# One core of Trainium2: the tail of each scan chunk moved into the next chunk, with GpSimd's differences between its products

## The chip, the cores and the metric

The kernel runs on one core of a Trainium2 chip. Its engines are TensorE (PE in the tables, and PEld for its weight loads), VectorE (DVE), ScalarE (ACT), GpSimd (POOL) and SyncE (SP, which issues most transfers). Each takes its instructions in program order and waits on semaphores that the others raise. The metric is the device time of one execution in microseconds (us), as the median of several runs; smaller is better.

## The reference

One layer of a model with three token mixers and a mixture of experts, all in fp32, on a prompt of 128 tokens and a sample of 2048 tokens. The part that matters here is two of the mixers, each run in both directions over the tokens:

```python
# _rwkv7, per token, 6 heads of 64, both directions
sa = jnp.einsum('dbhij,dbhj->dbhi', S, -kk_t)
S = S * w_t[..., None, :] + sa[..., None] * (kk_t * a_t)[..., None, :] + v_t[..., None] * k_t[..., None, :]
return S, jnp.einsum('dbhij,dbhj->dbhi', S, r_t)
# _gla, per chunk of tokens, 4 heads, both directions
att = jnp.einsum('dbthk,dbshk,dbtshk->dbhts', qc, kc, dec)
o = jnp.einsum('dbhts,dbshv->dbthv', att, vc) + jnp.einsum('dbthk,dbhkv->dbthv', qc * jnp.exp(b), S)
S = S * jnp.exp(bl)[..., None] + jnp.einsum('dbshk,dbshv->dbhkv', kc * jnp.exp(bl[:, :, None] - b), vc)
```

Around them stand a projection of the tokens, a third mixer, an output product, the routed experts and a final norm. The change leaves those alone.

## The kernel before

The program is a row of stages. The one that is touched is `stage_scans` (its tiles are called `scn_...`). It takes the 2176 tokens in 34 chunks of 64 (`NCH` = T / C), two directions at a time: `g` is the direction (0 forward, 1 backward), and most functions are called for `g` 0 and 1. Each engine has its own list of calls for one chunk (`chunk(c)` under `@block.tensor`, `@block.scalar`, `@block.vector`, `@block.gpsimd`), and `each_step` calls it 34 times. So the order of the work is written out by hand, once for each engine; nothing plans it.

What one chunk does, in the names that TensorE, ScalarE and VectorE share:

- The correction of the first mixer needs the inverse of a triangular 64x64 matrix per head. It is found by doubling, in `NL` = 5 levels. In level `l` TensorE makes `joined(c, l)` (tiles LM and T into bank `pY`), VectorE adds the identity (tile Ys, also called `joined` there), TensorE makes `grown(c, l)` (Ys and U into bank `pYU`), VectorE transposes that into T (`turned`), and ScalarE copies it into U (`grown`). ScalarE's copy waits for VectorE's transpose of the same bank (`t_step`), except in the last level.
- `values_seen`, `read_out`, `state_seen`, `keys_by_token` and `strict` are products of the chunk's records (tile plain) with each other and with the state S. `read_out` and `keys_by_token` have 64 rows and 128 columns of weights.
- `corrected` (tiles X and U) gives the corrections, which ScalarE copies into tile SV (`sa_done`); `state_grown` (SV and BK) gives the step of the state, which VectorE adds into S (`s_done`); `old_state_out` and `chunk_out` (SV and RK) give the two parts of the output. `state_grown` and `chunk_out` have 128 rows and 64 columns.
- The second mixer: GpSimd makes `differences` of sums of logarithms (tile D), ScalarE takes `magnitudes` and `decays` (tile F), GpSimd multiplies keys and queries with them (`decayed`: kh, qe, KF, QF). TensorE makes `attention`, which VectorE masks and sums (`attention_masked`, `attention_summed`), then `gla_added` and `gla_output`; ScalarE copies the output into tile gO (`go_done`), and VectorE updates the state gS (`gla_state`, `gs_done`).

Results live in eight banks of PSUM, and many of them share a bank: `g1` is banks 4 and 6, `g2` banks 5 and 7, and `read_out` writes banks 4 and 5. That is why `read_out` waits for `gs_done`, `o_done` and `go_done` of the chunk before it. In the program of before, everything of a chunk is done within the chunk's list: after `grown(c, 5)` come `corrected`, `gla_output`, `old_state_out`, `state_grown`, `chunk_out` and the rest.

SP loads the records three chunks ahead (`NB` = 3), once `freed` sees the states and outputs of the old chunk done, and stores the outputs.

A matrix product of the program stands in the trace as two matmul rows and two weight-load rows, so "x24" in a row of the timeline is 12 products.

## Time and profile before

| | |
|---|---|
| Median of 3 runs | 3583.4 us (3581.79 to 3586.96) |
| The profiled execution | 3593.62 us, its span 3591.9 us |
| TensorE busy over the span | 3171.3 us (88%), mean granted clock 0.944 |
| VectorE, ScalarE, GpSimd busy | 2275.4 us, 1611.8 us, 840.6 us |
| The scans | first `joined` at 985.5 us, last matmuls at about 1824 us |

The span is the time from the first to the last instruction of one profiled execution; that execution took 10.2 us more than the median. A time "at 1411" below is in microseconds from the start of this span. The granted clock is 1.0 at TensorE's upper level (2.4 GHz) and 0.5 at its lower one (1.2 GHz).

### The profile page before, as it was taken

What the parts mean: (1) busy time and instruction counts of PE and PEld (TensorE: products, weight loads), DVE (VectorE), ACT (ScalarE), POOL (GpSimd) and SP (SyncE); (2) the same over time, 40 slices, a digit from 0 to 9 for tenths busy, and PEclk for the clock granted to TensorE, in tenths of its full rate; (3) what the DMA queues carried; (4) which work ended last, traced back from release to release, by engine and by line L of the source; (5) the groups of instructions that cost most, each with busy time, mean ns of one, the idle gap of its engine ahead of it and who ended that gap; (6) DMA issues with size and microseconds to landing.
All of it is one profiled execution on the core that took longest, in us unless ns stands there. A gap on an engine that the chain in (4) does not pass through costs nothing. (4 is left out here: it accounts for less than half of the span.)

```text
span 3591.9 us, 91692 instructions
## 1 busy us (share of the span) xinstructions
PE 3171.3 (88%) x37497; PEld 2899.1 (81%) x37497; DVE 2275.4 (63%) x4488; ACT 1611.8 (45%) x2909; POOL 840.6 (23%) x1189
## 2 busy tenths in 40 slices
PE   4899979999599999999959981799999999999992
PEld 1887867767499889999957760799999999999992
DVE  2575548995467777777768768455555555555553
ACT  1412756665444444444446640344444444444442
POOL 0200000000165655666622200111211111121000
PEclk7999989999799999999979985899999999999996
DMA  4464335665644544444356632556666655666646
GB/s 177 110 208 154 98 92 189 207 190 164 179 103 97 125 128 103 101 96 96 85 136 190 188 105 94 171 184 188 191 207 187 188 184 185 188 203 192 187 150 217
DMA packets 582979, 560.14 MB, mean 156 GB/s; under 512 B 211408, under 2 KB 527120, under 8 KB 581692
## 3 DMA queue, kind: packets, MB, share of 16 engines
q1 hardware_dynamic: 552496, 467.21, 43.8%
q0 software_dynamic: 30160, 88.35, 8.9%
q8 instruction: 236, 3.87, 0.5%
q14 instruction: 87, 0.71, 0.1%
HBM read 418.20 MB, written 137.23 MB: 155 GB/s over the span
## 5 line engine op out<-in xcount | busy, mean ns | idle before, releaser
L3253 DVE TENSOR_TENSOR exp_wlo<-exp_raw,exp_whi 128x2048 fp32r<-128x2048 f32 x192 | 439.9, 2292 | 361.8 <-ACT exp_whi L3208 354.2
L3208 ACT CAST exp_whi<-exp_raw 128x2048 fp32r<-128x2048 f32 x189 | 360.0, 1905 | 75.2 <-DMA exp_raw<-in_w_up 75.2
L986 PE MATMUL mix_acc<-proj_hThi,mix_wlo 128*128 128x448 f32 (+3 forms) x920 | 357.0, 388 | 14.0 <-DVE mix_wlo L1354 14.0
L986 PE MATMUL mix_acc<-proj_hTlo,mix_whi 128*128 128x448 f32 (+3 forms) x920 | 334.8, 364 | 0.0
L986 PE MATMUL mix_acc<-proj_hThi,mix_whi 128*128 128x448 f32 (+3 forms) x920 | 334.5, 364 | 0.0
L3137 PE MATMUL moe_o<-moe_hidhi,exp_wlo 128*128 128x272 f32 x1024 | 306.2, 299 | 0.0
L3137 PE MATMUL moe_g<-moe_xThi,exp_wlo 128*128 128x272 f32 x1024 | 299.7, 293 | 1.0 <-DVE moe_xTlo L3257 1.0
L3124 POOL DMA_INDIRECT y<-moe_yo,exp_sel x32 | 51.3, 1603 | 1051.3 <-DVE moe_yo L3267 1046.4
L3137 PE MATMUL moe_g<-moe_xThi,exp_whi 128*128 128x272 f32 x1024 | 296.9, 290 | 0.0
L3137 PE MATMUL moe_u<-moe_xThi,exp_wlo 128*128 128x272 f32 x1024 | 296.6, 290 | 0.0
L3137 PE MATMUL moe_o<-moe_hidhi,exp_whi 128*128 128x272 f32 x1024 | 296.6, 290 | 0.0
L3137 PE MATMUL moe_u<-moe_xThi,exp_whi 128*128 128x272 f32 x1024 | 296.4, 289 | 0.0
L3137 PE MATMUL moe_g<-moe_xTlo,exp_whi 128*128 128x272 f32 x1024 | 295.6, 289 | 0.0
L3137 PE MATMUL moe_u<-moe_xTlo,exp_whi 128*128 128x272 f32 x1024 | 295.0, 288 | 0.0
L3137 PE MATMUL moe_o<-moe_hidlo,exp_whi 128*128 128x272 f32 x1024 | 294.5, 288 | 0.0
L1941 ACT COPY scn_U<-scn_b 128x192 f32<-128x192 f32 x340 | 106.4, 318 | 280.1 <-DVE scn_T L2251 204.8
L957 POOL DMA_DIRECT2D proj<-mix_out x115 | 62.5, 544 | 715.7 <-ACT mix_out L1126 715.7
L986 PEld LDWEIGHTS mix_acc<-proj_hThi,mix_wlo 128*128 128x128 f32 (+1 forms) x920 | 172.2, 187 | 59.4 <-issue 42.5
L3137 PEld LDWEIGHTS moe_g<-moe_xThi,exp_wlo 128*128 128x128 f32 x1024 | 193.5, 189 | 2.0 <-DVE moe_xTlo L3257 1.4
L3137 PEld LDWEIGHTS moe_o<-moe_hidhi,exp_wlo 128*128 128x128 f32 x1024 | 192.9, 188 | 1.8
L3137 PEld LDWEIGHTS moe_g<-moe_xTlo,exp_whi 128*128 128x128 f32 x1024 | 193.8, 189 | 0.0
L3137 PEld LDWEIGHTS moe_g<-moe_xThi,exp_whi 128*128 128x128 f32 x1024 | 193.3, 189 | 0.0
(369 smaller groups left out, 8556.2 us busy)
## 6 DMA issues: line engine op xcount, KB each, us to landing
exp_raw<-in_w_gate SPq DMA_DIRECT2D x64, 1024.0 KB, 5.3
exp_raw<-in_w_up SPq DMA_DIRECT2D x64, 1024.0 KB, 5.2
exp_raw<-in_w_down SPq DMA_DIRECT2D x64, 1024.0 KB, 5.3
scn_plain<-rec SPq DMA_DIRECT2D x68, 384.0 KB, 3.6
rec<-mix_arena SPq DMA_DIRECT2D x24, 896.0 KB, 4.3
proj<-mix_out POOLq DMA_DIRECT2D x88, 224.0 KB, 2.3
scn_grc<-grec SPq DMA_DIRECT2D x136, 128.0 KB, 3.9
mix_arena<-in_w_ada SPq DMA_DIRECT2D x12, 1024.0 KB, 6.5
```

The lines of the kernel that those rows point to most:

```text
L957: pool.dma_start(proj[c0:c0 + width, t0:t0 + tn], out[n % OUTS][0:width, 0:tn]).then_inc(out_stored[n % OUTS], 16)
L986: mm = pe.matmul(acc[n % ACCS][0:width, 0:tn], wt[:, k, 0:width], hT[hp][:, k, t0:t0 + tn], start=k == 0 and i == 0, stop=k == KD - 1 and ...
L1941: act.copy(Ui[c % 2][g][:, :, :], v3(pYU[g])).then_inc(u_step[g], 1)
L3124: pool.indirect_dma_start(out=y, out_offset=bass.IndirectOffsetOnAxis(ap=row(e, b, n), axis=0), in_=yo[0:n, b, :], in_offset=None, compute ...
L3137: mm = pe.matmul(ps[:, 0:N_SLOT], w[b][wp][:, k, tile * P:(tile + 1) * P], x[xp][:, k, :], start=k == 0 and i == 0, stop=k == KD - 1 and i ...
L3208: act.copy(w[k % RING][0][:, :, :], raw[k % RAW][:, :, :]).then_inc(hi_done[k % RING], 1)
L3253: dve.tensor_tensor(w[k % RING][1][:, :, :], raw[k % RAW][:, :, :], w[k % RING][0][:, :, :], ALU.subtract).then_inc(lo_done[k % RING], 1)
```

## The change

The lists of `stage_scans` are written anew. `each_step` now makes 35 steps; step `c` does the chunk's own work (`own`) and, among it, what the chunk before left over (`tail`): `gla_added`, `corrected`, `gla_output`, `chunk_out`, `state_grown` and `gla_state` of chunk `c - 1`. To have room for both, the results move in PSUM: `pSA` and `pS` go to banks 5 and 7 (`g2`), `pO` to banks 4 and 6 (`g1`), behind the columns that the second mixer uses.

`old_state_out` and ScalarE's and VectorE's work on its tile Old are gone: `chunk_out` adds both parts of the output in PSUM, a pair of 64x64 products and a pair of 128x64 products by turns, and ScalarE copies the sum out. `read_out` and `keys_by_token` are cut into 64x64 products, twice as many. SV holds value rows and corrections crosswise, so SP loads its value half with two transfers and not one. On GpSimd, `decayed` is cut in two (`levels_decayed` with KF and QF, `ends_decayed` with kh and qe), and `differences(0, c + 1)` stands between the two parts of direction 0. ScalarE takes the magnitudes of direction 1 after level 5 of the chunk and its decays at the start of the next one.

```diff
@@ -1729,14 +1730,14 @@
...
         pY, pYU = [bank[g][:, 0:HW] for g in range(G)], [bank[2 + g][:, 0:HW] for g in range(G)]
-        pSA, pS, pO = [[pY[g], pYU[g]] for g in range(G)], pY, pYU
...
         g1, g2 = [bank[4], bank[6]], [bank[5], bank[7]]
-        pOld = [g1[g][:, HW:2 * HW] for g in range(G)]
+        pO = [g1[g][:, HW:2 * HW] for g in range(G)]
+        pSA = pS = [g2[g][:, HW:2 * HW] for g in range(G)]
...
         def each_step(chunk):
-            for c in range(NCH):
-                chunk(c)
+
+            for c in range(NCH + 1):
+                chunk(c, c < NCH, c > 0)
...
-                        sp.dma_start(SV[u][HIGH, g, :, :, :].rearrange("t j h v -> t (j h v)"), v_rows[rows, :]).then_inc(rec_in[u], 16)
                         for h in range(2):
+                            sp.dma_start(SV[u][HALVES[1 - h], g, :, h, :], v_rows[rows, :].rearrange("t (j h v) -> h t j v", h=2, j=UN)[h]).then_inc(rec_in[u], 16)
...
-                def decayed(g, c):
+                def levels_decayed(g, c):
+
...
                     pool.wait_ge(expd[g], c + 1)
+                    pool.wait_ge(att_b[g], c)
+                    pool.tensor_tensor(KF[g][:, :, :, :], k.unsqueeze(1).to_broadcast([P, LEVELS, GN, C]), f[:, 0:LEVELS, :, :], ALU.mult).then_inc(kf_done[g], 1)
+                    pool.tensor_tensor(QF[g][:, :, :, :], q.unsqueeze(1).to_broadcast([P, LEVELS, GN, C]), f[:, 0:LEVELS, :, :], ALU.mult).then_inc(qf_done[g], 1)
+
+                def ends_decayed(g, c):
...
                     pool.wait_ge(go_mm[g], c)
                     pool.tensor_tensor(kh[g][:, :, :], k, f[:, LEVELS + 1, :, :], ALU.mult)
                     pool.tensor_tensor(qe[g][:, :, :], q, f[:, LEVELS, :, :], ALU.mult).then_inc(qk_done[g], 1)
-                    pool.tensor_tensor(KF[g][:, :, :, :], k.unsqueeze(1).to_broadcast([P, LEVELS, GN, C]), f[:, 0:LEVELS, :, :], ALU.mult).then_inc(kf_done[g], 1)
-                    pool.tensor_tensor(QF[g][:, :, :, :], q.unsqueeze(1).to_broadcast([P, LEVELS, GN, C]), f[:, 0:LEVELS, :, :], ALU.mult).then_inc(qf_done[g], 1)
...
-                def chunk(c):
-                    decayed(0, c)
+                def chunk(c, own, tail):
+                    if not own:
+                        return
+                    levels_decayed(0, c)
+                    if c + 1 < NCH:
+                        differences(0, c + 1)
+                    ends_decayed(0, c)
                     faded(0, c)
                     faded(1, c)
-                    if c + 1 < NCH:
-                        differences(0, c + 1)
-                    decayed(1, c)
+                    levels_decayed(1, c)
+                    ends_decayed(1, c)
                     if c + 1 < NCH:
                         differences(1, c + 1)
...
+                def corrected(c):
                     for g in range(G):
-                        act.wait_ge(sa_mm[g], n)
-                        for h in range(2):
-                            last = act.copy(SV[c % NB][LOW, g, :, h, :], v3(pSA[g][h][LOW, :]))
+                        act.wait_ge(sa_mm[g], c + 1)
+                        for h, p in enumerate(HALVES):
+                            last = act.copy(SV[c % NB][p, g, :, h, :], v3(pSA[g])[p])
                         last.then_inc(sa_done[g], 1)
...
+
+                def chunk_out(g, c):
+                    u = c % 2
+                    act.wait_ge(o_mm[g], c + 1)
+                    if c >= 2:
+                        act.wait_ge(o_out[g][u], 32 * (c // 2))
+                    act.copy(Os[g][u][:, :, :], v3(pO[g])).then_inc(o_done[g], 1)
...
+                def gla_out(g, c):
+                    u = c % 2
+                    act.wait_ge(go_mm[g], c + 1)
+                    act.wait_ge(s_done[g], c + 1)
+                    if c >= 2:
+                        act.wait_ge(go_out[g][u], 32 * (c // 2))
+                    act.copy(gOs[g][u][:, :, :], g2[g][:, 0:GN * GLA_DV].rearrange("p (j x) -> p j x", j=GN)).then_inc(go_done[g], 1)
+
+                def chunk(c, own, tail):
+                    more = c + 1 < NCH
+                    if tail:
+                        corrected(c - 1)
+                    if own:
+                        if c:
+                            decays(1, c)
+                        grown(c, 1)
+                    if tail:
+                        chunk_out(0, c - 1)
+                        chunk_out(1, c - 1)
+                    if own:
+                        grown(c, 2)
+                    if tail:
+                        gla_out(0, c - 1)
+                        gla_out(1, c - 1)
+                    if own:
+                        if more:
+                            magnitudes(0, c + 1)
+                        grown(c, 3)
...
@@ -2031,10 +2071,12 @@
                     u = c % NB
                     pe.wait_ge(gs_done[0], c)
                     pe.wait_ge(o_done[0], c)
+                    pe.wait_ge(s_done[0], c)
                     pe.wait_ge(go_done[0], c)
                     for x, j in units(g):
                         for h, p in enumerate(HALVES):
-                            mm = pe.matmul(cols(pRK[g][h], x, C), plain[u][p, j, 2 * C:4 * C], plain[u][p, j, C:2 * C], start=True, stop=True)
+                            for half, keys in ((HALVES[h], slice(2 * C, 3 * C)), (HALVES[1 - h], slice(3 * C, 4 * C))):
+                                mm = pe.matmul(cols(pRK[g][h], x, C)[half], plain[u][p, j, keys], plain[u][p, j, C:2 * C], start=True, stop=True)
                     if g:
                         mm.then_inc(rk_mm, 1)
...
                 def corrected(g, c):
                     pe.wait_ge(x_done[g], c + 1)
                     pe.wait_ge(u_step[g], NL * (c + 1))
+                    pe.wait_ge(masked[g], c + 1)
                     for x in range(UN):
-                        for h, p in enumerate(HALVES):
-                            mm = pe.matmul(cols(pSA[g][h], x, C)[LOW], Ui[c % 2][g][p, x, :], Xs[g][p, x, :], start=True, stop=True)
+                        mm = heads(cols(pSA[g], x, C), Ui[c % 2][g][:, x, :], Xs[g][:, x, :])
...
-                def old_state_out(g, c):
+                def chunk_out(g, c):
+
                     u, S = c % NB, Ss[segment(c)]
+                    pe.wait_ge(rk_done[g], c + 1)
+                    pe.wait_ge(sa_done[g], c + 1)
                     pe.wait_ge(masked[g], c + 1)
                     for x, j in units(g):
-                        mm = heads(cols(pOld[g], x, C), plain[u][:, j, C:2 * C], S[g][:, x, :])
-                    mm.then_inc(old_mm[g], 1)
-
-                def chunk_out(g, c):
-                    u = c % NB
-                    pe.wait_ge(rk_done[g], c + 1)
-                    for x in range(UN):
+                        out = cols(pO[g], x, C)
+                        heads(out, plain[u][:, j, C:2 * C], S[g][:, x, :], stop=False)
                         for h, p in enumerate(HALVES):
-                            mm = pe.matmul(cols(pO[g], x, C)[p], RK[g][:, x, h, :], SV[u][:, g, x, h, :], start=True, stop=True)
+                            mm = pe.matmul(out[p], RK[g][:, x, h, :], SV[u][:, g, x, h, :], start=False, stop=True)
                     mm.then_inc(o_mm[g], 1)
...
+                def chunk(c, own, tail):
+                    if own:
+                        joined(c, 1)
+                    if tail:
+                        for g in range(G):
+                            gla_added(g, c - 1)
+                        for g in range(G):
+                            corrected(g, c - 1)
+                    if own:
+                        grown(c, 1)
+                    if tail:
+                        gla_output(0, c - 1)
+                        chunk_out(0, c - 1)
+                        state_grown(0, c - 1)
+                    if own:
+                        joined(c, 2)
+                    if tail:
+                        gla_output(1, c - 1)
+                        chunk_out(1, c - 1)
+                        state_grown(1, c - 1)
+                    if own:
+                        grown(c, 2)
+                        if c in (NCH_CTX - 1, NCH_CTX):
+                            states_turned(c)
+                        read_out(0, c)
+                        read_out(1, c)
+                        joined(c, 3)
+                        values_seen(c)
+                        if c + 1 < NCH:
+                            strict(c + 1)
+                        grown(c, 3)
...
+                    if own:
+                        joined(c, 1)
+                    if tail:
+                        attention_summed(1, c - 1)
+                    if own:
+                        turned(c, 1)
+                    if tail:
+                        state_grown(0, c - 1)
+                    if own:
+                        joined(c, 2)
+                    if tail:
+                        state_grown(1, c - 1)
+                        gla_state(0, c - 1)
+                        gla_state(1, c - 1)
+                    if own:
+                        turned(c, 2)
+                        if c in (NCH_CTX - 1, NCH_CTX):
+                            states_turned(c)
+                        read_out(0, c)
+                        read_out(1, c)
+                        joined(c, 3)
+                        values_seen(0, c)
+                        values_seen(1, c)
```

TensorE, at the end of a chunk before (SV and RK are `chunk_out`, SV and BK `state_grown`, S and plain `old_state_out`; the first number of a tile's name is the direction):

```order
L1996 MATMUL scn_b6<-scn_S11,scn_plain2 64x64 x6
L2101 MATMUL scn_b0<-scn_SV2,scn_BK0 64x64 x6
L2101 MATMUL scn_b1<-scn_SV2,scn_BK1 64x64 x6
L2116 MATMUL scn_b2<-scn_SV2,scn_RK0 64x64 x6
L2116 MATMUL scn_b3<-scn_SV2,scn_RK1 64x64 x6
```

TensorE in the changed kernel, `chunk_out` and `state_grown` of direction 1, then `grown(c, 2)` and the start of `read_out`:

```order
L2035 MATMUL scn_b6<-scn_S11,scn_plain1 64x64 x2
L2153 MATMUL scn_b6<-scn_SV1,scn_RK1 64x64 x2
L2035 MATMUL scn_b6<-scn_S11,scn_plain1 64x64 x2
L2153 MATMUL scn_b6<-scn_SV1,scn_RK1 64x64 x2
L2035 MATMUL scn_b6<-scn_S11,scn_plain1 64x64 x2
L2153 MATMUL scn_b6<-scn_SV1,scn_RK1 64x64 x2
L2140 MATMUL scn_b7<-scn_SV1,scn_BK1 64x64 x6
L2035 MATMUL scn_b2<-scn_U01,scn_Ys0 64x64 x6
L2035 MATMUL scn_b3<-scn_U11,scn_Ys1 64x64 x6
L2079 MATMUL scn_b4<-scn_plain2 64x64 x2
L2079 MATMUL scn_b5<-scn_plain2 64x64 x2
```

The 128-row products stood in one piece of 24; now they stand in pieces of two, with 64-row products between them, and only `grown(c, 2)` stands between `state_grown` of direction 1 and `read_out`.

VectorE in the changed kernel, from the first `turned` of a chunk to its second `joined` and on to `turned(c, 2)`:

```order
L2293 STREAM_TRANSPOSE scn_T11<-scn_b3 128x192
L2341 SCALAR_TENSOR_TENSOR scn_S01<-scn_b5,scn_total,scn_Sd0 128x64 x3
L2288 TENSOR_TENSOR scn_Ys0<-scn_b0,scn_con 128x192
L2288 TENSOR_TENSOR scn_Ys1<-scn_b1,scn_con 128x192
L2341 SCALAR_TENSOR_TENSOR scn_S11<-scn_b7,scn_total,scn_Sd1 128x64 x3
L2331 SCALAR_TENSOR_TENSOR scn_gS01<-scn_gS01,scn_F00,scn_b4 128x96 x2
L2331 SCALAR_TENSOR_TENSOR scn_gS11<-scn_gS11,scn_F10,scn_b6 128x96 x2
L2293 STREAM_TRANSPOSE scn_T01<-scn_b2 128x192
L2293 STREAM_TRANSPOSE scn_T11<-scn_b3 128x192
```

The updates of both states, which stood at the end of a chunk, now stand ahead of the transposes of level 2.

ScalarE in the changed kernel, from the output copies (tile O) on:

```order
L1982 COPY scn_O01<-scn_b4 128x192
L1982 COPY scn_O11<-scn_b6 128x192
L1955 COPY scn_U00<-scn_b2 128x192
L1955 COPY scn_U10<-scn_b3 128x192
L1990 COPY scn_gO01<-scn_b5 128x192
L1990 COPY scn_gO11<-scn_b7 128x192
```

The copies into gO, which closed a chunk, now stand behind the two copies into U of level 2.

## Rows read from the trace of the kernel before

**Rows 1.** Busy time of each engine over one chunk, 1411.36 to 1435.36.

```profile
core 0: us, PE busy (x) PEld busy (x) DVE busy (x) ACT busy (x) POOL busy (x), PEclk, DMA share, GB/s
1411.36:1435.36 24.00, 22.99 (x656) 22.08 (x657) 18.54 (x53) 11.42 (x33) 15.03 (x24) 1.00 0.43 102
```

**Rows 2.** Timeline of TensorE over that chunk: start, busy us, [idle before <-releaser].

```profile
1412.76 0.54 PE L1996 MATMUL scn_b<-scn_S,scn_plain 64*64 64x64 f32 x12
1413.23 0.92 PE L2101 MATMUL scn_b<-scn_SV,scn_BK 128*64 128x64 f32 x24
1413.98 0.87 PE L2116 MATMUL scn_b<-scn_SV,scn_RK 128*64 128x64 f32 x24
1414.78 0.55 PE L1996 MATMUL scn_b<-scn_gv,scn_kT 64*64 64x96 f32 x8
...
1416.63 0.92 PE L1996 MATMUL scn_b<-scn_plain 64*64 64x64 f32 x24
1417.47 0.89 PE L2037 MATMUL scn_b<-scn_plain 64*128 64x64 f32 x12
...
1420.70 0.28 PE L1996 MATMUL scn_b<-scn_S,scn_plain 64*64 64x64 f32 x4
...
1422.10 0.87 PE L1996 MATMUL scn_b<-scn_U,scn_Ys 64*64 64x64 f32 x24
1422.89 1.56 PE L2048 MATMUL scn_b<-scn_con,scn_plain 64*128 64x64 f32 x24
1424.38 0.92 PE L1996 MATMUL scn_b<-scn_plain 64*64 64x64 f32 x24
1425.13 0.87 PE L1996 MATMUL scn_b<-scn_T,scn_LM 64*64 64x64 f32 x24
1425.83 0.63 PE L1996 MATMUL scn_b<-scn_con,scn_kh 64*64 64x64 f32 x16
...
1428.63 0.87 PE L1996 MATMUL scn_b<-scn_T,scn_LM 64*64 64x64 f32 x24
1430.43 0.92 PE L1996 MATMUL scn_b<-scn_U,scn_Ys 64*64 64x64 f32 x24 [0.94 <-DVE scn_Ys L2246]
...
1434.31 0.98 PE L1996 MATMUL scn_b<-scn_U,scn_Ys 64*64 64x64 f32 x24
1435.36 0.90 PE L2092 MATMUL scn_b<-scn_X,scn_U 64*64 64x64 f32 x21
```

**Rows 3.** Timeline of VectorE in the same chunk.

```profile
1413.85 1.24 DVE L2306 SCALAR_TENSOR_TENSOR scn_S<-scn_b,scn_total,scn_Sd 128x64 f32<-128x64 f32 x6
...
1415.54 1.04 DVE L2288 SCALAR_TENSOR_TENSOR scn_gS<-scn_gS,scn_F,scn_b 128x96 f32<-128x96 f32 x4
...
1422.66 0.73 DVE L2251 STREAM_TRANSPOSE scn_T<-scn_b 128x192 f32<-128x192 f32 x2 [0.92 <-PE scn_b L1996]
...
1431.70 0.32 DVE L2237 TENSOR_TENSOR scn_U<-scn_LM,scn_con 128x192 f32<-128x192 f32 x1
...
1432.35 0.65 DVE L2267 TENSOR_TENSOR scn_AM<-scn_b,scn_gcon 128x512 f32<-128x512 f32 x1
...
1433.39 0.69 DVE L2246 TENSOR_TENSOR scn_Ys<-scn_b,scn_con 128x192 f32<-128x192 f32 x2
...
1435.25 0.68 DVE L2267 TENSOR_TENSOR scn_AM<-scn_b,scn_gcon 128x512 f32<-128x512 f32 x1
```

**Rows 4.** Timeline of ScalarE in the same chunk.

```profile
1423.08 0.67 ACT L1941 COPY scn_U<-scn_b 128x192 f32<-128x192 f32 x2 [0.23 <-DVE scn_T L2251]
```

**Rows 5.** Transfers of the records on SP's queue: KB each, median us to landing.

```profile
scn_grc<-grec SPq DMA_DIRECT2D x136, 128.0 KB, 3.9
```

**Rows 6.** Two stalls of TensorE, in its timeline.

```profile
1234.25 0.39 PE L1996 MATMUL scn_b<-scn_U,scn_Ys 64*64 64x64 f32 x7 [2.04 <-issue]
...
1922.27 0.47 PE L2583 MATMUL out_o<-out_wohi,out_mlo 128*128 128x512 f32 x1 [1.97 <-DVE out_y L2721]
```

**Rows 7.** Busy time by stretch, behind the first stall and around the second.

```profile
1235.40:1238.80 3.40, 3.40 (x56) 3.28 (x58) 0.00 (x0) 1.51 (x7) 1.23 (x3) 0.50 0.02 5
1918.00:1928.00 10.00, 8.04 (x44) 6.57 (x44) 7.62 (x19) 7.93 (x14) 2.25 (x3) 1.00 0.76 179
```

More of the change, by code:

```diff
@@ L1709, in stage_scans @@
         RK, BK = ([st.sb(f"{x}{g}", [P, UN, 2, C]) for g in range(G)] for x in ("RK", "BK"))
-        Old = [st.sb(f"Old{g}", [P, UN, C]) for g in range(G)]
         Os = [[st.sb(f"O{g}{u}", [P, UN, C]) for u in range(2)] for g in range(G)]
@@ L1941, in grown, with found, keys_by_token @@
                         act.copy(Ui[c % 2][g][:, :, :], v3(pYU[g])).then_inc(u_step[g], 1)
-                def chunk(c):
-                    n, u, more = c + 1, c % 2, c + 1 < NCH
-                    grown(c, 1)
-                    if more:
-                        magnitudes(0, c + 1)
-                    act.wait_ge(x_mm, n)
+                def found(c):
+                    act.wait_ge(x_mm, c + 1)
                     for g in range(G):
                         act.copy(Xs[g][:, :, :], v3(pX[g])).then_inc(x_done[g], 1)
-                    grown(c, 2)
-                    act.wait_ge(bk_mm, n)
+                def keys_by_token(c):
+                    act.wait_ge(bk_mm, c + 1)
                     act.wait_ge(s_mm[1], c)
@@ new lines, in gla_out @@
+                def gla_out(g, c):
[25 more added lines that the diff above has]
+                        grown(c, 3)
+                        found(c)
+                        keys_by_token(c)
+                        keys_turned(0, c)
+                        keys_turned(1, c)
+                        grown(c, 4)
+                        if more:
+                            decays(0, c + 1)
+                        grown(c, 5)
+                        if more:
+                            magnitudes(1, c + 1)
@@ new lines, in chunk @@
+                def chunk(c, own, tail):
[29 more added lines that the diff above has]
+                        grown(c, 3)
+                        state_seen(c)
+                        keys_by_token(c)
+                        joined(c, 4)
+                        keys_turned(c)
+                        attention(0, c)
+                        grown(c, 4)
+                        attention(1, c)
+                        joined(c, 5)
+                        grown(c, 5)
@@ new lines, in chunk @@
+                    if own:
[7 more added lines that the diff above has]
+                        values_seen(1, c)
+                        turned(c, 3)
+                        if more:
+                            strict(0, c + 1)
+                        joined(c, 4)
+                        if more:
+                            strict(1, c + 1)
+                            pairs(0, c + 1)
+                        turned(c, 4)
+                        attention_masked(0, c)
+                        joined(c, 5)
+                        if more:
+                            pairs(1, c + 1)
+                        attention_masked(1, c)
+                        attention_summed(0, c)
```

121 lines of the change are left out of this document (15 added, 106 removed).

## Prediction

> **What bounds the kernel now.** I first read the busy time of the stretch that the change touches. In one chunk of 24.00 us (it is typical: no stall for code and the full clock) TensorE is busy for 22.99 us, VectorE for 18.54, GpSimd for 15.03 and ScalarE for 11.42 [rows 1]. So the scans are bound by the order of TensorE's work, and the question is what the new order does to it. Next the timeline of TensorE in that chunk, where the length of a block is its start to the start of the next. A block of 24 rows of 64x64 takes 0.70 us when nothing is in its way (1425.13 to 1425.83), or 29 ns a row [rows 2]. All that is over 0.70 is either a wait or a price of the form. The waits: `grown(c, 4)` stands right behind `joined(c, 4)` and starts 1.80 us after it, 1.10 too late, and `corrected` starts 1.05 us after `grown(c, 5)`, 0.35 too late [rows 2]. Smaller ones (before `values_seen` and `gla_added`) I put at 0.3 together. That is about 1.8 us of waits, and 22.2 us of work.
>
> **The price of a change of form.** `values_seen`, between a block of 64x64 and one of 64x128, takes 0.84 us for 24 rows. The five blocks from it to `state_seen`, 1416.63 to 1420.70, take 4.07 us [rows 2]. The blocks of 128-row weights cost the same 29 ns a row in themselves: 48 rows take 1.55 us (1413.23 to 1414.78) where 1.40 is their share, and the 12 rows ahead of them 0.47 where 0.35 is theirs [rows 2]. So entering and leaving that form costs 0.12 + 0.15 = 0.27 us, and a little more in the first rows behind; I take 0.15 us for each change. The Trainium skill has a rule for this (TensorEngine Tiling (Array Packing), Key Properties): changing the tiling mode, though not a change of tile within it, drains TensorE. By it, too, each small piece pays as much as a large one, and it speaks against this change.
>
> **The change on TensorE, per chunk.**
> - Gain: `read_out` in 64x64 products. The five blocks become 120 rows of one form, 3.50 us for 4.07: -0.57. `keys_by_token` with its neighbours (1422.10 to 1425.13, 3.03 us [rows 2]) becomes 24 + 48 + 24 rows, 2.80: -0.23. Together -0.80.
> - Loss: `chunk_out` now takes turns between two 64x64 and two 128x64 products, three times per direction, and `state_grown` follows in the 128-row form. That is six changes of form per direction, 12 in a chunk, where this part had 2: 10 x 0.15 = +1.5.
> - The number of products is otherwise the same. Work: 22.2 - 0.8 + 1.5 = 22.9 us per chunk.
>
> **The waits in the new order.** A result lands about 0.2 us after the last row of a block starts; that is how far a block's busy time, 0.87, reaches over its 0.70 [rows 2]. I take 0.05 to 0.1 us from an engine's end to the next engine's start.
>
> *At `read_out(0, c)`.* It writes banks 4 and 5, so it waits for `go_done[0]`, the copy into gO of direction 0. That copy is behind both copies into U of level 2, these are behind VectorE's transposes of level 2, and these are behind the updates of S of direction 1 and of both gS, which wait for the last `state_grown`. From the start of `state_grown(1)` as 0: TensorE is done with its 12 rows and the change of form at 0.47 and with `grown(c, 2)` at 1.2, and has nothing else in line. VectorE starts on S at 0.6; three updates are half of 1.24 us, four of gS are 1.04 [rows 3], so it comes to the transposes at about 2.2. From the start of two transposes to the start of the copies into U are 0.42 us (1422.66 to 1423.08 [rows 3, 4]), and the two copies are 0.67 [rows 4]: 3.2. The copy into gO, 0.33 as one of them, ends at 3.5, and `read_out` starts then. Stall: 3.5 - 1.2 = 2.3 us in each chunk. Its bounds: 1.4 if VectorE were at the transposes as soon as `grown(c, 2)` lands (1.4 and not 2.2, with 0.1 less per handing over), 2.6 with 0.1 more at each. I keep 2.3. Before, this copy was made at the end of the chunk, with nothing of TensorE waiting.
>
> *Around the end of a chunk.* `grown(c, 5)` now stands right behind `joined(c, 5)`, as `grown(c, 4)` did. With VectorE free it waits for a half's result, a Ys of 0.35 [rows 3] and the way to and fro: 0.33. Then, from the start of `joined(c, 5)`: VectorE has Ys until 1.2, `pairs(1)` 0.65 (1431.70 to 1432.35), masking 1.04 (1432.35 to 1433.39) until 2.95, and the sums of direction 0, 1.25 (1433.39 to 1435.25 less two Ys), until 4.2; only then Ys of the next chunk's level 1 [rows 3]. TensorE comes to `gla_added(1)`, which needs that mask, at 2.77 and waits until 3.1, comes to `grown(c, 1)` at 4.15 and waits until 4.6. With slow first rows behind each stall these are 0.33 + 0.35 + 0.5 = 1.2 us.
>
> The other blocks I followed in the same way: `grown(c, 2)`, `grown(c, 3)`, `grown(c, 4)` and both `attention` find their inputs, because other work of TensorE now stands between them. That takes away the 1.10 us of before.
>
> *The other queues.* GpSimd has 15 us of work in over 26 and its new order has `differences(0, c + 1)` early, so ScalarE's magnitudes never wait for it; I cost the move named in the title at nothing, and it is covered by several microseconds. VectorE loses the addition of the output, ScalarE swaps two copies for two; neither is the bound. SP issues two more transfers a chunk, and frees a slot about half a chunk later, since the state is finished in the next chunk; transfers land 3.9 us after their issue [rows 5], with most of a chunk to spare before `strict` and the magnitudes need them. Nothing.
>
> **The sum.** 22.9 + 2.3 + 1.2 = 26.4 us per chunk for 24.0 before: +2.4, 33 times: +80 us.
>
> **The clock.** A stall of 2.3 us every chunk is also a risk for TensorE's clock. The idle time in the trace would be about 2.1 us. In the scans TensorE stood idle for 2.04 us before 1234.25 [rows 6], and from 1235.40 the granted clock was 0.50 (1.2 GHz) for 3.4 us [rows 7]; elsewhere an idle time of 1.97 us, before 1922.27, left it at 1.00 [rows 6, 7]. New stalls are just above the one that cost it. In 3.4 us at half clock 1.7 us of work are lost, and nothing behind `read_out` has slack on TensorE. I take a fall in two chunks of three: 0.65 x 1.7 x 33 = +36 us; the bounds are 0 and +56.
>
> The profiled execution was 3593.6 us and would be 3593.6 + 116 = 3710; it lay 10 us over the median of its runs, so the forecast for the median is 3583.4 + 116 = 3700 us.
>
> **The rivals.**
> - *The clock holds.* Then 3583 + 80, about 3663 us. For it: the 1.97 us; against it: the 2.04. Chance 0.17.
> - *Four tiles at once.* `read_out` and `keys_by_token` now use all four quarters of the array. If these ran four at a time, their 96 rows would take 1.4 us and not 2.8: 46 us less, about 3655. Against it: every 64x64 and 128x64 block runs at 29 ns a row, whichever parts it uses, in pairs of rows [rows 2]. Chance 0.07. It is what the Trainium skill would let one hope for (TensorEngine Tiling (Array Packing), Key Properties): tiles operate independently and can run in parallel.
> - *Waits elsewhere too*: records late on SP's queue, or GpSimd held by `s_done` until late in the chunk. One more microsecond per chunk, over 3730. Chance 0.08.
> - *The other side: faster.* The copy into gO comes in time. It would if `go_done[0]` were raised within 1.2 us of the start of the last `state_grown`; then 22.9 + 0.3 to 1.2 of waits is 23.2 to 24.1 per chunk, and the total 3557 to 3585. For it: 1.8 us of waits do go away. Against it: the chain of S, gS, T, U and gO is 3.4 us long by the rows above. Chance 0.12 for a gain of over 0.2%, 0.05 for within 0.2%.
> - The forecast itself: 0.51.
>
> About 0.2% (7 us) is what a measurement of this kernel can tell from no change. Slower by more: 0.83. The range, 3640 to 3740, takes in the clock at both bounds, a stall of 1.7 to 2.6 us and the four tiles; it leaves out the two cases on the other side.
>
> **What would show it.** In the timeline of TensorE after: an idle time of about 2.1 us before the first `read_out` of every chunk, released by ScalarE's copy into gO; chunks of 26 to 28 us; `chunk_out` in pieces of four rows, 1.4 us for 24 (0.7 in one form); `grown(c, 4)` without a wait; the clock at 0.50 for 3.4 us behind many of the stalls. I am wrong if `read_out` starts right behind `grown(c, 2)`, if pieces of four rows cost no more than others, or if chunks are at 24 us or less.

## The result, and the profile after

The changed kernel took 3732.1 us (median of 4 runs, 3724.9 to 3736.3) against 3582.6 us for the kernel before (4 runs on the same chip, 3580.4 to 3587.0). The ratio is 1.0414, with a 95% interval of 1.0393 to 1.0435: slower by about 149 us. The profiled execution of after has a span of 3733.4 us, 141.5 more than that of before. From the first product of the scans to the last it is 842.9 us before and 983.5 after, +140.6, so all of it lies in the scans. From one chunk to the next the median is 24.14 us before and 28.50 after; in the cleanest chunks (the third shortest of each) it is 23.95 and 26.73.

The busy times of the whole page of after moved little (TensorE 3200.0 us for 3171.3, the others by 13 to 33 us), which says that most of the time went into waits and not into work:

```profile
PE 3200.0 (86%) x39129; PEld 2903.8 (78%) x39129; DVE 2288.3 (61%) x4420; ACT 1624.5 (44%) x2909; POOL 873.8 (23%) x1189
```

The view of waits names them. First TensorE in the scans of before (who waits, for whom, us in total, times, longest):

```profile
PE scn_b L1996 <- DVE scn_Ys L2246: 20.7, 28, 0.9
PE scn_b L1996 <- issue: 12.2, 16, 4.0
```

The same view of after:

```profile
PE scn_b L2079 <- ACT scn_gO L1990: 63.9, 33, 2.0
PE scn_b L2035 <- issue: 48.3, 52, 2.3
PE scn_b L2035 <- DVE scn_Ys L2288: 16.5, 32, 0.5
PE scn_b L2035 <- DVE scn_T L2281: 14.3, 24, 2.4
PE scn_b L2035 <- DVE scn_AM L2312: 7.7, 33, 0.3
```

So there are three new things: a wait for ScalarE's copy into gO, 33 times (31 of them of 2.04 us; the first two, where `states_turned` stands ahead of `read_out`, of 0.3); four times as much "issue", idle time in which TensorE waited for no semaphore at all; and waits for the transpose behind VectorE's `pairs` and for its masks.

The timeline of TensorE over one chunk of after answers to [rows 2]:

```profile
1412.69 0.90 PE L2035 MATMUL scn_b<-scn_U,scn_Ys 64*64 64x64 f32 x24
1413.39 1.60 PE L2035 MATMUL scn_b<-scn_QF,scn_KF 64*64 64x64 f32 x48
...
1415.02 0.90 PE L2035 MATMUL scn_b<-scn_T,scn_LM 64*64 64x64 f32 x24
1416.02 0.92 PE L2035 MATMUL scn_b<-scn_U,scn_Ys 64*64 64x64 f32 x24
1416.77 0.52 PE L2035 MATMUL scn_b<-scn_T,scn_LM 64*64 64x64 f32 x12
1417.89 0.56 PE L2035 MATMUL scn_b<-scn_T,scn_LM 64*64 64x64 f32 x12 [0.60 <-DVE scn_T L2281]
1418.29 0.50 PE L2035 MATMUL scn_b<-scn_gv,scn_kT 64*64 64x96 f32 x8
1419.02 0.55 PE L2035 MATMUL scn_b<-scn_gv,scn_kT 64*64 64x96 f32 x8 [0.23 <-DVE scn_AM L2312]
1419.37 0.89 PE L2035 MATMUL scn_b<-scn_X,scn_U 64*64 64x64 f32 x24
1420.78 0.92 PE L2035 MATMUL scn_b<-scn_U,scn_Ys 64*64 64x64 f32 x24 [0.52 <-DVE scn_Ys L2288]
...
1425.48 0.28 PE L2035 MATMUL scn_b<-scn_S,scn_plain 64*64 64x64 f32 x4
1425.69 0.34 PE L2153 MATMUL scn_b<-scn_SV,scn_RK 128*64 128x64 f32 x4
1425.96 0.33 PE L2035 MATMUL scn_b<-scn_S,scn_plain 64*64 64x64 f32 x4
...
1426.91 0.52 PE L2140 MATMUL scn_b<-scn_SV,scn_BK 128*64 128x64 f32 x12
1427.36 0.92 PE L2035 MATMUL scn_b<-scn_U,scn_Ys 64*64 64x64 f32 x24
1430.32 0.93 PE L2079 MATMUL scn_b<-scn_plain 64*64 64x64 f32 x48 [2.04 <-ACT scn_gO L1990]
1431.04 0.90 PE L2035 MATMUL scn_b<-scn_T,scn_LM 64*64 64x64 f32 x24
1431.73 1.60 PE L2035 MATMUL scn_b<-scn_plain 64*64 64x64 f32 x48
1433.13 0.90 PE L2035 MATMUL scn_b<-scn_U,scn_Ys 64*64 64x64 f32 x24
```

Read it by starts. `grown(c, 4)` starts at 1412.69 without a wait. `chunk_out` for one direction is 24 rows from 1425.48 to 1426.91, 1.43 us in pieces of four rows. `grown(c, 2)`, at 1427.36, has 0.70 us of rows, so `read_out` at 1430.32 is 2.26 us late. The 48 rows at 1431.73 are `values_seen` and `strict`, 24 each; they take 1.40 us, 29 ns a row as before. The 48 rows at 1430.32 are `read_out` in its new form, and they take 0.72 us (to 1431.04), 15 ns a row. In the wide form the same work takes twice as long: the 24 rows of `keys_by_token` from 1422.89 to 1424.38 in [rows 2] are 1.49 us. Over the chunks at full clock `read_out` and `keys_by_token` together have a mean of 3.12 us before and 1.56 after. So where all four 64x64 quarters of the array are used, four rows run at once, and not two. The 12 rows of `joined(c, 1)` that need the second direction's pairs start 0.77 us late (1417.89, against 1416.77 + 0.35).

Why those are late stands in the timelines of VectorE and of GpSimd (POOL) around the same place:

```profile
1415.61 0.71 DVE L2288 TENSOR_TENSOR scn_Ys<-scn_b,scn_con 128x192 f32<-128x192 f32 x2 [0.56 <-PE scn_b L2035]
1416.23 1.19 DVE L2279 TENSOR_TENSOR scn_U<-scn_LM,scn_con 128x192 f32<-128x192 f32 x1
1417.45 0.38 DVE L2281 STREAM_TRANSPOSE scn_T<-scn_U 128x192 f32<-128x192 f32 x1
```

```profile
1415.39 1.81 POOL L1885 TENSOR_TENSOR scn_KF<-scn_grc,scn_F 128x768 f32<-128x768 f32 x1 [10.22 <-ACT scn_F L1943]
1417.16 1.93 POOL L1886 TENSOR_TENSOR scn_QF<-scn_grc,scn_F 128x768 f32<-128x768 f32 x1
```

The addition in `pairs`, 0.32 us in [rows 3], takes 1.19 here: it ends at 1417.42, just behind GpSimd's KF (1417.20). Over the scans that addition has a mean of 330 ns before and 685 ns after.

The clock, in the windows behind one of the waits (at `read_out`, 1513.91) and with the same columns as [rows 7]:

```profile
1514.40:1517.80 3.40, 3.40 (x86) 3.40 (x80) 1.75 (x7) 0.88 (x1) 3.40 (x7) 0.50 0.78 215
```

Such a stretch at half clock comes 19 times in the scans of after (68.3 us) and twice in those of before (10.2 us). 13 of the 19 start about a gO wait of 2.04 us and five about an issue wait of 1.89 to 2.30 us. The other 18 gO waits of that length cost no clock.

### The profile page after: what moved, and what is told of

Its sections match the earlier page's. It is cut to its first block and busy times, and to the rows that moved or that the text cites. A ratio compares the mean times of both kernels' runs of the same rounds, so it can differ in the third digit from the quotient of the medians.

```text
span 3733.4 us, 95088 instructions
## 1 busy us (share of the span) xinstructions
PE 3200.0 (86%) x39129; PEld 2903.8 (78%) x39129; DVE 2288.3 (61%) x4420; ACT 1624.5 (44%) x2909; POOL 873.8 (23%) x1189
```

## The experiments

In all of them "before" means runs of the kernel before on the same chip: 3578.7 us for e1 to e4, 3585.1 for e5 to e8, 3581.4 for e9 to e12. Times are compared by their ratios to it; sums of waits and of half clock are over the scans of the profiled execution, all lines together. The interval of a ratio is about 0.2% to either side, so two versions less than some 15 us apart are not told from each other by their times alone. The cleanest chunk is the third shortest of a run; it can still hold a wait for instructions. Means of blocks are over the chunks at full clock, from the starts of their rows.

### The wait for the copy into gO

**e1: the copy first.**

```
 grown(c, 2)  ->  gla_out(0, c - 1)
 gla_out(0, c - 1)  ->  grown(c, 2)
 gla_out(1, c - 1)
```

> The changed kernel with one line moved: ScalarE's copy into gO of direction 0 stands ahead of its two copies into U of level 2. My theory: read_out waits on the chain S, gS, T, U, gO. With the copy early it waits only for gS of direction 0, some 1.7 us sooner per chunk: 33 x 1.7 = 56 us less, and with an idle time of 0.3 to 0.5 us the clock no longer falls, another 29 us (19 falls of 1.7 us in the changed kernel, less those that stay): 3732 to about 3645 us. Rival 1, the stall is the stall of a bank or of another semaphore: no change, 3732. Rival 2, the clock falls for reasons other than this stall: 3675.

Measured: 3668.4 us, 1.0238 (1.0213 to 1.0263), 63 us less than the change as it was (1.0414 - 1.0238 is 0.0176 of 3580), where 87 were expected. 63.9 us of waiting for gO became 13.1 us for VectorE's gS, which is 51 us; issue rose by 6, and the stretches at half clock fell from 19 to 3. The wait is real, and neither rival fits. If it cost its full length, some 18 us of the 63 are left for the clock; half of the 55 us less at half clock would be 27.

**e2: the wait filled.** 24 products of 64 columns (48 rows) ahead of `read_out`, into free columns. They add work and leave the order alone.

> The changed kernel with 24 more products of 64x64 (a constant with itself, into columns of a bank that nobody reads) between grown(c, 2) and read_out, 1.4 us of TensorE work inside the stall of 2.2 us; all else as it was. If the stall costs the clock, TensorE is idle for 0.6 us only, the falls go and the kernel is faster by up to 29 us although it does more work: about 3703 us. If the clock falls for another reason, 3732 us or a little more. If the stall is not a wait for ScalarE but TensorE's own, 1.4 us per chunk more: 3778.

Measured: 3724.3 us, 1.0393 (1.0369 to 1.0417). The gO wait fell to 19.9 us in all, half clock to 5 stretches and 20.5 us. Yet only about 8 us came back, and the interval overlaps that of the change as it was (1.0393 to 1.0435). 48 us less at half clock could give up to 24; issue rose by 4 us. So the clock behind these waits was worth at most 24 us and more likely some 10 to 20 (12 here, 18 in e1), less than the +36 forecast.

### The price of a change of form

**e3: eight changes for twelve.** The middle unit of `chunk_out` does its two kinds of product in the other order, so that like stands beside like.

```
+late = x == 1
+if not late: heads(out, plain.., S.., stop=False)
 pe.matmul(out[p], RK.., SV.., start=late, stop=not late)
+if late: heads(out, plain.., S.., start=False)
```

> The changed kernel with the middle head pair of chunk_out in reverse order (128-row products first), so that the pieces are 4, 8, 8, 4 rows and a chunk has 8 changes of form and not 12; the same products. My theory: 4 x 0.15 us per chunk on TensorE ahead of the last state_grown, on which the stall hangs: 20 us less, about 3712. Rival, small pieces do not pay for a change of form: 3732.

Measured: 3716.0 us, 1.0381 (1.0356 to 1.0407), 12 us less, with an interval that overlaps that of the change as it was. The trace is clearer. `chunk_out` of one direction, 1.43 us in the changed kernel, takes 1.13 here, from 1414.57 to 1415.70: 0.30 us for two changes of form, or 0.15 each, as the prediction had it. The cleanest chunk is only 0.41 us shorter (26.73 to 26.32) for four changes, since the waits for other engines in it are 0.17 us longer.

**e12: e1 and e3 together.**

> The changed kernel with two of the earlier edits together: gla_out(0) ahead of ScalarE's copies of U 2 (alone 3668.4 us) and the middle unit's products in chunk_out turned round (alone 3716.0 us, 12 to 16 us below the changed kernel). If they add up: about 3653 us. If the time that fewer changes of form free is lost again to late instructions (54.6 us already in the first): 3660 to 3668 us. Either way above the kernel before, since the shorter rows, the slower additions of VectorE and ten more changes of form stay.

Measured: 3635.4 us, 1.0154 (1.0139 to 1.0170), which is 93 us below the change as it was and 30 below e1. They add up at least (63 and 12 us alone); only one stretch at half clock is left. It is the best order found for the changed kernel, and still 55 us above the kernel before. Issue is 34 us more than before (47.2 for 12.7). The timeline of TensorE shows both forms, `chunk_out` of one direction in 1.14 us (1404.44 to 1405.58) and the 48 rows of `keys_by_token` in 0.72:

```profile
1404.44 0.28 PE L2036 MATMUL scn_b<-scn_S,scn_plain 64*64 64x64 f32 x4
1404.65 0.45 PE L2156 MATMUL scn_b<-scn_SV,scn_RK 128*64 128x64 f32 x8
...
1405.58 0.52 PE L2141 MATMUL scn_b<-scn_SV,scn_BK 128*64 128x64 f32 x12
...
1416.33 0.93 PE L2092 MATMUL scn_b<-scn_con,scn_plain 64*64 64x64 f32 x48
1417.05 0.90 PE L2036 MATMUL scn_b<-scn_T,scn_LM 64*64 64x64 f32 x24
```

### Where "issue" comes from

The expectations call two reasons theory A and theory B. A: the changed kernel's many small packets (values in rows of 256 bytes) keep the transfer engines from bringing TensorE's instructions in time. B: TensorE uses up instructions faster than they are brought, because the short form has twice as many rows and takes half the time.

**e5: long rows.** The value half of SV comes in whole rows of 1536 bytes.

```
-sp.dma_start(SV[u][HALVES[1 - h], g, :, h, :], v_rows[..]..[h])
+sp.dma_start(SV[u][HALVES[1 - h], g, :, :, :].., v_rows[rows, :])
```

> The changed kernel with the value half of SV loaded in whole rows of 1536 bytes (two transfers per direction as in the changed kernel, but 64 packets each in place of 192 of 256 bytes; ScalarE then overwrites the half that holds corrections). In the changed kernel TensorE stands for 48.7 us in 54 stalls that no semaphore explains (12.7 us in 18 before), each about 1.4 us behind the landing of 16 KB of its instructions. Theory A, the fetch is late because the many small packets hold its queue up: most of the 36 us come back, about 3700 us. Theory B, the fetch is late because TensorE now runs through more rows per microsecond: no change, 3725 to 3732.

Measured: 3745.2 us, 1.0459 (1.0439 to 1.0479), issue 44.0 us. The small packets that the change added were not it. With e9 below, which adds more rows of 256 bytes and has next to no issue, A falls. Why e5 was 16 us slower than the change, which neither theory had, stays open; 14 us more at half clock (23 times for 19) are at most 7 of it.

**e7: quarters in the kernel before.** Only the form of `read_out` and `keys_by_token`, one product of 128 columns by two of 64, is put into the kernel before. It leaves out the crosswise order of keys and values that the form needs for the second head, so its output is wrong; the products are as many and as large as in the changed kernel, and only its time is read.

> The kernel before with read_out and keys_by_token alone in 64x64 products, as the changed kernel has them. By the prices of the prediction TensorE's work is 0.80 us less per chunk: 27 us faster, about 3552, if nothing else changes. If four tiles ran at once it would be 1.4 us more per chunk: about 3505. If rows per microsecond make the fetch of instructions late (theory B above), stalls without a semaphore grow from 12.7 us towards 40 and take the gain back: 3575 to 3585.

Measured: 3611.3 us, 1.0072 (1.0054 to 1.0091): slower by 26 us, for a form with less work, and above all three expectations. `read_out` and `keys_by_token` fell from 3.12 to 1.74 us a chunk (43 of the 48 rows of `keys_by_token` run from 1400.25 to 1400.90, 15 ns each), 47 us over 34 chunks. But issue went from 12.7 to 95.2 us in 89 waits, and no chunk is free of it: the cleanest is 0.23 us shorter (23.95 to 23.72) with 1.98 us of issue inside. Behind the late instructions 19 us of waits for VectorE disappeared (Ys 20.7 to 5.8, T 4.2 to none), and half clock rose from 10.2 to 30.7 us, which is at most 10. Together -47 + 83 - 19 + 10 = +27. Its view of waits and its timeline of TensorE:

```profile
PE scn_b L1996 <- issue: 79.0, 70, 2.5
...
PE scn_b L2050 <- issue: 14.3, 14, 1.9
```

```profile
1401.66 0.68 PE L1996 MATMUL scn_b<-scn_T,scn_LM 64*64 64x64 f32 x15
1404.27 0.45 PE L1996 MATMUL scn_b<-scn_T,scn_LM 64*64 64x64 f32 x8 [1.93 <-issue]
```

The wait cuts through the middle of a block of 24 rows whose inputs are there. No order of work explains that; a missing instruction does. The records of the transfers say the same. Instructions come in packets of 16384 bytes, about 1.1 us each, on a queue of their own. In e7 all 58 issue waits of over 0.8 us end 1.1 to 1.7 us behind the end of such a packet, and in after 25 of 26; a moment taken at random lies there 12 or 13 times in 100. They also stand where TensorE has just run four rows at once: 64 of the 89 begin within 3 us of such a row, where a moment taken at random lies 35 times in 100.

**e9: the wide form back in the changed kernel.** The reverse of e7.

```
-pe.matmul(cols(pRK..)[half], plain[u][p, j, keys], ..)   # twice, 64 columns
+pe.matmul(cols(pRK..), plain[u][p, j, (2 + h) * C:(4 + h) * C], ..)
+sp.dma_start(plain[u][HALVES[1], js, REC:REC + C], ..2 * C:3 * C..)
```

> The changed kernel, with the read-out of keys and the keys by token (48 products of 64 columns against 64 rows a chunk) put back as 24 products of 128 columns against 64 rows. The crosswise order that the second head needs comes from one more transfer, which lays that head's first block of keys once more behind its second (64 rows of 256 bytes for each of six units). Theory B (instructions are fetched late where TensorE's rows are short and many): TensorE's idle time put down to issue falls from 48.7 us to 10 to 25 us; the wider form costs about 0.8 us in each of 34 chunks, +27 us by the prediction's own term; together -10 to 0 us against the changed kernel, about 3725 us. Rival (the late instructions have to do with the order, or with the number of instructions of the other engines): issue stays above 40 us and the form's +27 us is all that is seen, about 3758 us.

Measured: 3778.1 us, 1.0566 (1.0543 to 1.0588), 54 us above the change as it was. Half of theory B is seen as clearly as can be, since issue went from 48.7 to 2.3 us:

```profile
PE scn_b L2036 <- issue: 2.3, 5, 1.1
```

But the time rose by 54 us, where the expectations were -10 to 0 and about +26. The cleanest chunk is 1.07 us longer (27.80 for 26.73), +36; and the clock is at half for 180.9 us, not 68.3, since behind 24 of its 31 gO waits of 2.04 us, exactly as long as before, there is now a stretch twice as long (and behind three more one of 3.4 us). The timeline of TensorE in e9 and the windows behind it:

```profile
1224.18 2.19 PE L2079 MATMUL scn_b<-scn_plain 64*128 64x64 f32 x18 [2.04 <-ACT scn_gO L1991]
```

```profile
1224.20:1230.70 6.50, 6.50 (x94) 6.38 (x96) 2.39 (x8) 1.32 (x3) 5.30 (x11) 0.50 0.64 155
```

In the sum stand +36 for the form, -46 for issue, and at most half of the 113 us more at half clock, +56: together +46, and the profiled scans are 48.8 us longer (1032.3 for 983.5).

**e10: e9 without the gO wait.** e12 in the wide form, so that the clock is out of the comparison.

> As e9_wide_again, with ScalarE's copy of gla_out(0) moved ahead of its copies of U 2, and with the middle unit's two products in chunk_out turned round (8 changes of form a chunk for 12). Against e12_first_one_form, its twin in the narrow form: theory B says issue falls to 10 to 25 us from 50 to 65 us there, and the time is 10 to 25 us below its twin, about 3635 us. Rival (the form's price is paid in full and issue stays): about 3680 us, 25 us above its twin.

Measured: 3640.9 us, 1.0168 (1.0152 to 1.0183), against 1.0154 for e12: 5 us apart, with intervals that overlap. Both spend under 7 us of the scans at half clock. Issue is 11.3 us here and 47.2 there (-36). `read_out` and `keys_by_token` have a mean of 2.97 us a chunk here and 1.57 there, so the short form saves 1.40 us a chunk, 48 us over 34. Of that 36 go to late instructions and some 5 to the 16 rows behind its joined block (`keys_turned`, 0.63 us for 0.47), which leaves 7 for the 5 that were measured. (The cleanest chunks, 25.38 us and 24.48, are only 0.90 apart because the second holds 0.78 us of issue.) Issue fell as theory B said, but the total did not; the expectation priced the form at 0.8 us a chunk, as if two quarters ran at once.

### VectorE's additions beside GpSimd

**e4: the pairs earlier.** `pairs(1, c + 1)` right behind `pairs(0, c + 1)`, away from GpSimd's products.

> The changed kernel with VectorE's pairs(1, c + 1) straight behind pairs(0, c + 1), ahead of the transposes of level 4. In the trace of the changed kernel its addition takes 1.19 us, while GpSimd multiplies keys, and 0.33 us in the kernel before. Theory: contention of the two engines, on the chain Ys 5, pairs, mask, sums, Ys 1 that holds TensorE at the start of a chunk. Moved to where GpSimd is idle it takes 0.33, and the chain is shorter by 1.2 + 0.4 = 1.6 us: up to 50 us less, about 3685. Rival, the slow addition is a wait for the copy into X or a product (the wait for sa_mm) and moves along with the instruction: 1.19 us remain, less than 20 us gained.

Measured: 3720.5 us, 1.0394 (1.0370 to 1.0417), 7 us less. That is within the noise, and 35 us short of the expectation, although the addition of `pairs` is back to 352 ns, against its rival. Now a sum of the attention stands beside GpSimd: its mean went from 650 to 1191 ns, and TensorE's waits for Ys from 16.5 to 42.8 us.

**e6: GpSimd later.** KF and QF of direction 0 wait for `att_sum[0]`.

```
+if g == 0: pool.wait_ge(att_sum[0], c)
 pool.tensor_tensor(KF.., k.., f.., ALU.mult)
```

> The changed kernel with GpSimd's products with KF and QF of direction 0 waiting until VectorE's sums of direction 0 of the chunk before are done; nothing else moved. Theory: VectorE's addition in pairs(1) (1.19 us) and its sums (0.58 us on the mean) are slow because GpSimd multiplies at that time. They fall to 0.33 and 0.49, the chain that holds TensorE at the start of a chunk is shorter by 0.86 + 0.2, and the kernel is 35 us faster: about 3697. Rival, the late products hold TensorE or ScalarE later in the chunk, and what is gained at its start is lost there: 3720 to 3735.

Measured: 3763.5 us, 1.0502 (1.0483 to 1.0520), 31 us more, above the expectation and its rival. The loss moved again, to the sums of direction 1. Here the timelines of VectorE and of GpSimd show the mechanism twice in a row:

```profile
1427.38 0.54 DVE L2320 TENSOR_TENSOR scn_AM<-scn_AM 128x384 f32<-128x384 f32 x1
1427.95 0.43 DVE L2322 TENSOR_TENSOR scn_AM<-scn_AM 128x256 f32<-128x256 f32 x1
...
1429.15 1.95 DVE L2320 TENSOR_TENSOR scn_AM<-scn_AM 128x384 f32<-128x384 f32 x1
1431.14 1.92 DVE L2322 TENSOR_TENSOR scn_AM<-scn_AM 128x256 f32<-128x256 f32 x1
```

```profile
1428.87 1.82 POOL L1887 TENSOR_TENSOR scn_KF<-scn_grc,scn_F 128x768 f32<-128x768 f32 x1 [13.87 <-DVE scn_att L2324]
1430.64 2.13 POOL L1888 TENSOR_TENSOR scn_QF<-scn_grc,scn_F 128x768 f32<-128x768 f32 x1
```

The first sum begins inside KF (until 1430.69) and ends at 1431.10; the second begins inside QF (until 1432.77) and ends at 1433.06. Direction 0's same two sums, with GpSimd idle, take 0.54 and 0.43 us in the rows above them. The operations that suffer read both inputs from SBUF; masks and Ys, which read one from PSUM, and the transposes keep their 0.65, 0.35 and 0.38 us. The Trainium skill has this rule (SBUF — State Buffer, SBUF: two separate sides): a VectorE operation with two SBUF inputs and a GpSimd operation that reads SBUF exclude each other, and the later one blocks until the first is done. The traces agree, with these numbers.

**e8: e1, e3, e5 and e6 together.**

> The changed kernel with four edits together: the copy into gO first, the middle pair of chunk_out reversed, SV loaded in whole rows, GpSimd's products of direction 0 later. From 3668 for the first alone: 12 to 16 us for the second as measured, up to 35 for the last, up to 30 for the rows if theory A holds: between 3590 and 3625. If the remaining loss against the kernel before were only the four changes of form still added, it would be at or below 3580.

Measured: 3694.6 us, 1.0314 (1.0297 to 1.0332), 27 us above e1 alone and 70 above the range expected. The parts from e5 and e6, which lose by themselves, lose here too (sums at 1186 ns, 55.8 us of waits for transposes).

### A version that beats both

**e11: the kernel before, with `pairs(0, c+1)` behind `joined(c, 4)`.**

```
     strict(1, c + 1)
-    pairs(0, c + 1)
 joined(c, 4)
+if more: pairs(0, c + 1)
```

> The kernel before, with VectorE's pairs(0, c+1) (0.33 + 0.38 us, which nobody waits for until the next chunk) behind joined(c, 4) and no longer ahead of it. There TensorE waits for Ys 4 ahead of grown(c, 4) (0.94 us in chunk 17; waits for Ys sum to 20.8 us in 28 places over the scans). If that wait is only VectorE's turn, 0.6 to 0.7 us go in about 28 chunks: -17 to -20 us, about 3564 us. Rival (something else comes just as late: the transpose of T 4 behind the pairs, the masked attention, or late instructions where TensorE now runs without the pause): -5 to 0 us, about 3580 us.

Measured: 3569.9 us (5 runs, 3561.5 to 3572.4), 0.9961 (0.9948 to 0.9975): faster than before by 14 us by the ratio, 11 by the medians. That is 0.4%, small but outside the noise, and the profiled scans are 13 us shorter. The wait of `grown(c, 4)`, 0.94 us in [rows 2], in the timeline of TensorE, and what is left in the view of waits (20.7 us before):

```profile
1416.63 0.87 PE L1996 MATMUL scn_b<-scn_T,scn_LM 64*64 64x64 f32 x24
1417.79 1.12 PE L1996 MATMUL scn_b<-scn_U,scn_Ys 64*64 64x64 f32 x24 [0.29 <-DVE scn_Ys L2246]
```

```profile
PE scn_b L1996 <- DVE scn_Ys L2246: 5.5, 20, 0.3
```

## Why the prediction came out as it did

The direction was right and the time 32 us above the forecast, inside the range. That it came so near is partly luck: a gain of some 42 us and two losses of about 33 and 36 were all left out of the sum. By its own steps:

- **The stall at `read_out`, 2.3 us.** Right: 2.26 us by the starts, in 31 of 33 chunks, released by the copy into gO as said, and e1 shows that the copy's place in ScalarE's order is the cause.
- **Changes of form in `chunk_out`, +1.5 us.** Right. The rows of `chunk_out`, `old_state_out` and `state_grown` have a mean of 3.8 us a chunk after and 2.4 before, +1.4, and e3 finds 0.15 us a change. The rule that was weighed there (TensorEngine Tiling (Array Packing), Key Properties, in the Trainium skill), that a change of tiling mode drains TensorE, agrees with these rows.
- **The short form of `read_out` and `keys_by_token`, -0.8 us.** This step failed twice. It gave the 96 rows 2.80 us at 29 ns each, and they take 1.56, since four quarters run at once: 1.24 us a chunk or 42 us over the scans more gain than the sum has. And it took a block's length from rows alone, but TensorE's instructions then come late: 83 us more of issue in e7, 36 in e12 against e10. What the step put at -27 us over the scans was -5, within the noise, in e12 against e10 and +26 in e7.
- **Waits around the chunk's end, 1.2 us.** Too small. `grown(c, 5)` was 0.30 late (0.33 said), `gla_added(1)` 0.38 (0.35), `grown(c, 1)` 0.71 (0.5), and `joined(c, 1)` 0.77, where none was forecast. The sum, 2.16 us, is 1.0 more (33 us in all), and most of it follows from the row of 1.19 us: VectorE was followed with [rows 3], where nothing of GpSimd's lies beside that addition.
- **"The other queues: nothing."** Wrong for GpSimd. As forecast, next to nobody waits for it (2.0 us, once); it is in the way on the side of SBUF.
- **The clean chunk, 26.4 us** (+2.4): 26.73, +2.8, or +95 us over 34 chunks for the +80 said. Errors of opposite sign nearly cancel in it: the four quarters make it 1.24 us shorter than said and the waits 1.0 longer. The last 0.6 are small pieces, such as `keys_turned` (0.63 us for 0.47); not all of them were found.
- **The clock, +36 us.** The risk was read rightly from two rows, but a wait of that length cost the clock in 13 of 31 chunks and not in two of three, and with those behind late instructions 17 more falls came, not 22; with 58 us more at half clock that is at most +29, and e1 and e2 put the part behind the gO waits at some 10 to 20.
- **Not in the sum at all: issue, +36 us.** The terms now stand at 95 + 29 + 36 = 160 at most, for 141 measured. That the surplus is overlap, as a wait for instructions gives other engines time to catch up, fits e7 but is not shown here.

Of the rivals, "the clock holds" and "faster" did not happen. "Four tiles at once", to which the prediction gave 0.07, is what TensorE did: the 48 rows of `read_out` take 0.72 us, which bears out what the prediction quotes beside that rival. Its total of 3655 us did not come, because late instructions and the longer waits took the 46 us back and more. The argument against it, 29 ns a row whichever parts a block uses, could not tell: the 64x64 blocks of [rows 2] are made by `heads`, which uses two of the four quarters only, and `chunk_out` and `state_grown` have 128 rows. "Waits elsewhere too" had the right size, one microsecond per chunk, but not the cause.

What stays open: which of the 31 waits of 2.04 us costs the clock, and why its stretch is twice as long in e9; and why e5 was slower than the change.

## What to carry to other kernels

Follow a new order on each engine's queue to the end of every chain, also for copies that only store a result: this change lost the most to one copy that stood behind two others on ScalarE. Products of 64x64 that use all four quarters of the array ran twice as fast as those that use two, so price such a block from a row that uses four. But look at the idle time put down to issue before and after: at 15 ns a row most of the gain was eaten by instructions that came late (36 of 48 us in e12 against e10), and in e7 more than all of it. And ask, for each VectorE operation with two inputs in SBUF, what GpSimd does at that moment: its price is then GpSimd's, 1.2 to 1.9 us for 0.3 to 0.5.

## What the runs showed of the chip

- TensorE's instructions arrive in packets of 16384 bytes that take about 1.1 us; in the kernels above, waits for them were 2.3 us in all (e9) to 95.2 us (e7), single ones up to 2.5 us in e7. The Trainium skill (Runtime: NRT & Kernel Launch, Instruction fetch mechanics) calls the cost of such a boundary mostly hidden. In e9 it was; with the same products in four quarters it was not.
- Rows of 64 columns in two quarters of the array take 29 ns each, in all four quarters 15 ns (48 rows of `read_out` in 0.72 us). The 24 rows of 128 columns that do the same work take 1.49 us, 62 ns each.
- The same wait of 2.04 us was followed by half clock in 13 of 31 chunks for 3.4 us (after), and in e9 in 27 of 31, in 24 of them for 6.8 us.
- A change between the 64-row and the 128-row form of TensorE cost 0.15 us in e3 (`chunk_out` in 1.13 us for 1.43, for two changes fewer).
- A VectorE addition with both inputs in SBUF took 1.19 us for 0.32 beside a GpSimd product of 1.81 us, and sums of 0.54 and 0.43 us took 1.95 and 1.92.
